# Two of the six gate projections moved from the scan to between the loads of the memory keys and values

**Profiler page.** How to read it: one execution, slowest core, us unless ns; L and a number is a source line. 1 busy time by engine, 2 the same in 40 slices (tenths; PEclk the granted TensorE clock), 3 DMA queues, 4 the chain that set the end, 5 groups by cost and what they waited for, 6 DMA issues and landing times.

```text
span 424.3 us, 5716 instructions; the slowest of 8 cores (415.0 to 424.3 us)
## 1 busy us (share of the span) xinstructions
PE 385.0 (91%) x2161; PEld 288.4 (68%) x2161; DVE 299.4 (71%) x404; ACT 222.4 (52%) x338; POOL 94.4 (22%) x81
## 2 busy tenths in 40 slices
PE   0799999899989949999999999999686999999993
PEld 0798987865669737999886666656343666666661
DVE  1786499336988903437437877499997799998894
ACT  3655433194764113454326455266663888887660
POOL 1456450210595440003005645100000000000000
PEclk9999999999998875888588888888996999999997
DMA  8983920049616049100006778969995899999971
GB/s 197 339 251 99 277 76 1 2 132 314 247 19 211 6 104 311 80 2 2 0 2 203 241 206 233 365 189 328 329 368 205 308 330 322 349 336 324 347 301 31
DMA packets 28245, 84.69 MB, mean 200 GB/s; under 512 B 7510, under 2 KB 7622, under 8 KB 28090
## 3 DMA queue, kind: packets, MB, share of 16 engines
q1 hardware_dynamic: 26842, 80.44, 57.4%
q0 software_dynamic: 1376, 3.89, 3.6%
HBM read 82.88 MB, written 1.55 MB: 199 GB/s over the span
## 4 chain that ended last, share of the span: by engine, by line
PE 69%; DVE 16%; DMA 6%; ACT 4%; SPq 3%; issue 2%; DVEq 0%; ACTq 0%
PE psum L458 45%; PE psum L561 10%; DVE ring_low L1307 4%; DVE sub_terms L1451 3%; DMA x_window<-xT 3%; PE psum L811 3%; PE psum L795 2%; PE psum L567 2%; PE psum L471 2%; SPq L915 1%; DMA inverse_T<-diag_t 1%; DVE strict_lower L1418 1%; DVE sub_t L1452 1%; DMA sub_n<-diag_n 1%; ACT ring_high L1073 1%
## 5 line engine op out<-in xcount | busy, mean ns | idle before, releaser
L1073 ACT CAST ring_high<-ring 128x1024 fp32r<-128x1024 f32 x132 | 136.8, 1049 | 60.9 <-DMA ring<-w_all 36.2
L1307 DVE TENSOR_TENSOR ring_low<-ring,ring_high 128x1024 fp32r<-128x1024 f32 x104 | 130.4, 1290 | 11.4 <-ACT ring_high L1073 7.0
L977 POOL TENSOR_TENSOR ring_low<-ring,ring_high 128x1024 fp32r<-128x1024 f32 x28 | 68.7, 2463 | 105.0 <-ACT ring_high L1073 105.0
L458 PE MATMUL psum<-x_parts_high,ring_high 128*128 128x264 f32 x128 | 38.3, 299 | 12.4 <-DVE ring_low L1307 9.8
L458 PE MATMUL psum<-x_parts_low,ring_high 128*128 128x264 f32 x128 | 37.4, 292 | 0.0
L458 PE MATMUL psum<-x_parts_high,ring_low 128*128 128x264 f32 x128 | 37.4, 292 | 0.0
L458 PEld LDWEIGHTS psum<-x_parts_high,ring_high 128*128 128x128 f32 x128 | 25.2, 197 | 13.4 <-DVE ring_low L1307 9.8
L458 PE MATMUL psum<-ring_high,x_T_high 128*80 128x512 f32 x64 | 26.3, 411 | 0.4 <-DVE x_T_low L1320 0.4
L458 PE MATMUL psum<-ring_high,x_T_low 128*80 128x512 f32 x64 | 25.9, 405 | 0.0
L458 PE MATMUL psum<-ring_low,x_T_high 128*80 128x512 f32 x64 | 25.9, 405 | 0.0
L458 PEld LDWEIGHTS psum<-x_parts_low,ring_high 128*128 128x128 f32 x128 | 25.3, 198 | 0.0
(11 more groups left out here) (393 smaller groups left out, 787.9 us busy)
## 6 DMA issues: line engine op xcount, KB each, us to landing
ring<-w_all SPq DMA_DIRECT2D x142, 512.0 KB, 8.5
ln_rows<-ln SPq DMA_DIRECT2D x4, 512.0 KB, 7.1
x_window<-xT SPq DMA_DIRECT2D x2, 528.0 KB, 9.5
mem_T<-memT POOLq DMA_DIRECT2D x1, 1024.0 KB, 11.5
x_window<-xT SPq DMA_DIRECT2D x1, 792.0 KB, 12.2
cst<-consts POOLq DMA_DIRECT2D x1, 704.0 KB, 8.8
cache_mem_k_T<-cmkT POOLq DMA_DIRECT2D x1, 512.0 KB, 5.5
cache_mem_v<-cmv POOLq DMA_DIRECT2D x1, 512.0 KB, 7.4
```

The costliest lines, as they stand in the source:

```text
L458: mm = pe.matmul(out, stands[x], moves[w], start=start and n == 0, stop=stop and n == 2)
L977: pool.tensor_tensor(ring_low[slot], ring[slot], ring_high[high % HIGHS], ALU.subtract).then_inc(sem("w_low_pool"), 1)
L1073: act.copy(ring_high[m % HIGHS], ring[PLAN[n][0]]).then_inc(sem("w_high"), 1)
L1307: dve.tensor_tensor(ring_low[slot], ring[slot], ring_high[m % HIGHS], ALU.subtract).then_inc(sem("w_low"), 1)
```

**Timings so far.**

| what | value |
|---|---|
| time, median of 3 runs | 416.98 us (416.12 to 417.43) |
| span of the profiled execution | 424.3 us on its slowest core (cores 415.0 to 424.3) |
| TensorE matmuls busy | 385.0 us, 91% |
| VectorE busy | 299.4 us, 71% |
| ScalarE busy | 222.4 us, 52% |
| GpSimd busy | 94.4 us, 22% |
| cast of a load to its high word (ScalarE), mean | 1.049 us, x132 |
| low word of a load on VectorE, mean | 1.290 us, x104 |
| low word of a load on GpSimd, mean | 2.463 us, x28 |
| HBM read | 82.88 MB, 199 GB/s over the span |

**Reference program.**

```python
qkv, a, b, z, q_s, k_s, v_s, q_x, gate_pre = split_in(x @ w_in[l])
o_g, conv_new, s_new = gdn_branch(qkv, a, b, z, conv0, s0, ...)      # chunks, triangular solve, then a scan
o_s = swa_prompt(q_s, k_s, v_s, attn_sinks[l])
mk, mv = mem_kv(mem_prompt, w_mem_kv[l])                             # mem @ w, keys | values
o_x = mem_attention(q_x, mk, mv)
gates = jnp.split(jax.nn.sigmoid(gate_pre), N_BRANCH, axis=-1)       # 3 x 1024 columns: six products of 512
merged = gates[0] * (branches[0] @ w_branch[0])
for i in range(1, N_BRANCH):
    merged = merged + gates[i] * (branches[i] @ w_branch[i])
x = layer_norm(DN_ALPHA * x + merged @ w_o, ln1_g, ln1_b)
x = layer_norm(DN_ALPHA * x + jnp.square(jax.nn.relu(x @ w_up)) @ w_down, ln2_g, ln2_b)
```

**Modification.** Gates 0 and 1 (eight loads of 24) are computed between the loads of the memory keys and values: TensorE takes a load of one and a load of the other by turns. Their results go to a place of their own in the region of the ring's second part, which has one slot fewer. The store of the diagonal blocks is issued before the load of key 3, the way back before the load of gate piece 5. The scan has less side work and fewer pieces of it in some of its gaps. The split of x's own rows is done earlier on ScalarE and VectorE.

```diff
-SLOTS, X_SLOTS, LATE_SLOTS = 3, 4, 5
+SLOTS, X_SLOTS, LATE_SLOTS = 3, 3, 5
...
+EARLY_GATES = 2
+def memory_and_gates():
+    return [load for i in range(4) for load in (("mk", i), ("gate", i))] + \
+        [load for i in range(4) for load in (("mv", i), ("gate", 4 + i))]
...
-              + [("qx", i) for i in range(4)] + [("mk", i) for i in range(4)] + [("mv", i) for i in range(4)]
-              + [("gate", i) for i in range(4 * GATES)] + [("branch", i) for i in range(12)]
+              + [("qx", i) for i in range(4)] + memory_and_gates()
+              + [("gate", i) for i in range(4 * EARLY_GATES, 4 * GATES)] + [("branch", i) for i in range(12)]
...
-    name = LOAD_ORDER[n][0]
-    return name in ("q", "z", "mk", "mv") or (name == "gate" and n % 2 == 1)
+    name, i = LOAD_ORDER[n]
+    if name == "gate":
+        return i in (2, 3) if i < 4 * EARLY_GATES else i % 2 == 1
+    return name in ("q", "z", "mk", "mv")
...
+DIAG_STORE, DIAG_BACK = LOAD_AT["mk", 3], LOAD_AT["gate", 5]
...
+        gs_early = by(new("gates_early", EARLY_GATES * 512, R_X + X_SLOTS * LOAD), EARLY_GATES)
...
-            for stop, first in ((("vs", 0), FIRST_X), (("dec", LAST), FIRST_MK), (("dv", LAST), FIRST_GATE),
+            for stop, first in ((("vs", 0), FIRST_X), (("dec", LAST), FIRST_MK), (("kk", LAST), DIAG_STORE),
+                                (("qk", 0), DIAG_BACK), (("dv", LAST), LOAD_AT["gate", 4 * EARLY_GATES]),
...
+            early_gates = [gate_job(j, pool="g") for j in range(EARLY_GATES)]
             for i in range(H):
                 w = weights("mk", i)
...
                 used(mm, "mk", i)
+                if i == 0:
+                    pe.wait_ge(*said_by("own_low"))
+                next(early_gates[0])
...
                     used(mm, "mv")
                 else:
                     used(mm)
+                next(early_gates[1])
...
-                for j in range(GATES):
-                    yield from token_job("gate", "gate", j, own, load0=4 * j)
+                for j in range(EARLY_GATES, GATES):
+                    yield from gate_job(j)
...
-                    aside(2)
+                    aside(1 if last else 2)
                     pe.wait_ge(sem("ws_out"), n)
...
-                aside(2)
+                aside(2 if n < 2 else 1)
...
-                if n == LOAD_AT["mv", 0]:
+                if n == DIAG_STORE:
...
-                if n == FIRST_GATE:
+                if n == DIAG_BACK:
                     sp.wait_ge(*said_by("sub_out"))
...
-            result("qk")
+            result("qk", more=5)
             out("qk", dve.tensor_tensor(qkd[0:OWN, :, :], heads(BANK["qk", 0])[0:OWN, :, 0:OWN], DEC[0:OWN, LAST, :, 0:OWN],
                                         ALU.mult))
+            dve.wait_ge(*said_by("own_high"))
+            dve.tensor_tensor(xop[1], xw, xop[0], ALU.subtract).then_inc(says("own_low"), 1)
```

More of the change, by code:

```diff
@@ L112 @@
 ACT_ONCE = ("wab_high", "q_out", "qtr_out", "qsilu_out", "z_out", "own_kept", "sqq_out", "ks_out", "vs_out", "softplus", "nq_out",
-            "rnq_out", "qs_out", "gexp_out", "qx_out", "qst_out", "qkt_out", "qxt_out", "own_high", "mv_out", "exp_w",
+            "rnq_out", "qs_out", "gexp_out", "qx_out", "own_high", "qst_out", "qkt_out", "qxt_out", "mv_out", "exp_w",
             "sws_out", "ms_out", "mss_out", "pt1_out", "pt2_out", "pts_out", "mpt_out", "mst_out", "o_rms")
 DVE_ONCE = ("wab_low", "qconv_out", "ab_out", "abt_out", "logits", "g_out", "gb_out", "qn_out", "gsum_out", "gdif_out",
-            "qk_out", "sub_out", "own_low", "max_w", "max_s", "max_m", "max_n", "sw_prob", "sws_prob", "m_prob", "ms_prob",
+            "qk_out", "own_low", "sub_out", "max_w", "max_s", "max_m", "max_n", "sw_prob", "sws_prob", "m_prob", "ms_prob",
             "probs_zero", "s0_decayed", "qs_s_out", "oi_out", "o_ms", "og_out")
@@ L350, in heads, with gate_rows @@
             return by(ps[b], H)
+        def gate_rows(j):
+            return (gs_early if j < EARLY_GATES else gs)[0:OWN, j, :]
         TURNED_ORDER = ([(n, 0) for n in ("ow", "ows", "om", "oms", "ogt")] + [("mtr", 0), ("mtr", 1), ("xtr", 0), ("xtr", 1)]
@@ L623, in _, with gate_job @@
             turned("qst", qstok, OWN)
+            def gate_job(j, pool="m"):
+                return token_job("gate", "gate", j, own, load0=4 * j, pool=pool)
+            early_gates = [gate_job(j, pool="g") for j in range(EARLY_GATES)]
             for i in range(H):
@@ L773, in side_work @@
                 yield
-                pe.wait_ge(*said_by("own_low"))
-                for j in range(GATES):
-                    yield from token_job("gate", "gate", j, own, load0=4 * j)
+                for j in range(EARLY_GATES, GATES):
+                    yield from gate_job(j)
             side = side_work()
@@ L1175, in _ @@
             out("qx", act.copy(qxtok[0:OWN, :], r[0:OWN, :]))
+            act.wait_ge(*said_by("own_kept"))
+            act.copy(xop[0], xw).then_inc(says("own_high"), 1)
             for t in range(NT):
@@ L1187, in _, with gate @@
                 out("mk", act.copy(mkT[:, i, :], result("mk", i)[:, 0:NMEM]))
+            def gate(j):
+                out("gate", act.activation(gate_rows(j), result("gate", j)[0:OWN, :], ACT.Sigmoid))
+            gate(0)
             result("qkt")
@@ L1192, in _ @@
             out("qxt", act.copy(qxs[:, :, 0:ST], r[:, :, CHUNK:]))
-            act.wait_ge(*said_by("own_kept"))
-            act.wait_ge(*done("qx"))
-            act.copy(xop[0], xw).then_inc(says("own_high"), 1)
             act.copy(mv[:, 0, :], result("mv"))
             out("mv", act.copy(mv[:, 1, :], ps[BANK["mv", 0] + 1]))
+            gate(1)
             def square(stage, t, dst):
@@ L1258, in _ @@
                                    ).then_inc(says("o_rms"), 1)
-                out("gate", act.activation(gs[0:OWN, j, :], result("gate", j)[0:OWN, :], ACT.Sigmoid))
+                gate(j)
             high_part("ogt")
@@ L1455, in _ @@
             last.then_inc(says("sub_out"), 1)
-            dve.wait_ge(*said_by("own_high"))
-            dve.tensor_tensor(xop[1], xw, xop[0], ALU.subtract).then_inc(says("own_low"), 1)
             for g in range(2):
@@ L1584, in _ @@
                     i, m = 2 * n + half, merged[rows, 512 * half:512 * half + 512]
-                    r, gate = result("branch", i, LOW_AHEAD if n < 2 else 1)[rows, :], gs[rows, 2 * br + half, :]
+                    r, gate = result("branch", i, LOW_AHEAD if n < 2 else 1)[rows, :], gate_rows(2 * br + half)
                     if n == 0:
```

**Predicted.** The prediction took the scan to be bound by TensorE; +16 us for the later inversion, -13.3 us saved in the scan and +1 us for stalls and the ring slot gave about 3.5 us longer: 420.5 us, range 412.5 to 426.

**Effect.** The kernel now needs 6.3% more time.

The changed kernel took 443.55 us (443.13 to 467.01), the kernel before 417.21 us on the same chip (416.12 to 417.90). The ratio is 1.0634, with a 95% interval of 1.0602 to 1.0667: 6.3% slower, where 0.8% was forecast.

A forecast was written before the change was run, and what follows sets the result against it.

The forecast's parts named there:

- 16 us for the later inversion: Around the diagonal blocks' inversion: it begins near 174 us instead of 158.7 us, extra low words add about 1 us; +16.
- 13.3 us saved: In the scan: eight gate pieces of 1.66 us each taken out save 13.3 us.
- 1 us for stalls and the ring: In the scan: 1 us allowed for TensorE waiting on a low word ahead of VectorE's addition and for the lost slot.
- The scan is bound by TensorE: In the scan: TensorE runs twelve gate matmuls in 3.32 us without a gap, so removing eight pieces saves 13.3 us.
- The keys, values 0 and 1 and gate pieces 0 to 4, loaded before the inverses go back, are done near 153 us: Before the inversion: as much TensorE work as all keys and values before; the way back is issued not before 153.4 us.
- Extra low words ahead of the substitution add about 1 us: On VectorE before the inversion: low words made ahead of its substitution add about 1 us.
- Five loads are issued only behind the way back of the inverses: Before the inversion: first lands near 159 to 160 us, words take 2.3 us, then 42 matmuls take 11.6 us.
- The strongest way to the other side, 413 us: Loads land from 156 us, clock recovers during gates, scan keeps its saving, inversion near 169 us; faster had chance 0.28.

**Why the prediction was wrong.**

The direction was right and the size far off: 420.5 us was forecast, in a range up to 426 us, and 443.55 us was measured. The terms of the forecast (16 us for the later inversion, 13.3 us saved, 1 us for stalls and the ring) add up to 3.7 us, taken as 3.5. The main cause is that three in-order engines, SyncE, VectorE and ScalarE, came to wait for the wrong thing around the inversion of the diagonal blocks. The store of the diagonal blocks stood behind the ring slot of a key load (10.3 us in the trace), the strict lower parts that it stores stood behind a low word on VectorE (4.9 us), ScalarE stood 15.1 us before a far load with finished results behind it, so that TensorE idled 16.8 us, and the return of the inverses stood ahead of five loads that TensorE needed. With these orders changed (the store and the return ahead of slot waits, the return four loads later in the order, the strict lower parts before the low word, ScalarE's look-ahead bounded) and the gates left where the change put them, the kernel took 422.2 us against some 415 us of the kernel before in that session: 1.8% longer instead of 6.3%.

- **The scan is bound by TensorE, so eight gate pieces out of it save 13.3 us, at 3.32 us for twelve matmuls: the mechanism right, the size somewhat too large.** The rate came from a profile with a clock of 0.81. At the clock of the changed kernel's scan (1.00) twelve matmuls take 2.94 us, so eight pieces are 11.8 us. Only six of the eight stood between the first and the last state product, 8.8 us at that rate; the other two stood behind the scan. With the normalisation rows loaded later, which takes a wait out of the scan, first to last state product took 50.3 us, against 58.5 us in the kernel before with the smaller ring (both at a clock of 1.00): 8.2 us saved, nearly all of the 8.8 us. In the changed kernel itself it was 57.2 us, because VectorE's step of the last block stood behind a low word of a late branch load (TensorE idled 4.1 us there, and its granted clock from 280 to 290 us was 0.68).
- **1 us for the stalls and for the lost ring slot: too small.** The kernel before, with one slot fewer and nothing else changed, took 420.6 and 423.3 us against 416.1 and 417.6 us, about 5 us, where the forecast had 1 us for both.
- **The keys, values 0 and 1 and gate pieces 0 to 4, loaded before the inverses go back, are done near 153 us, and the way back is issued by 153.4 us as before: this is the step that failed.** It assumed that the store, the substitution and ScalarE's work kept their times when loads were put between them, and had no wait for any of it. The store began at 133.7 us, not 118.5 us. The way back was issued from 162.1 to 166.3 us, the keys and gate pieces up to 3 ended at 158.3 us and the values began only at 175.7 us. The diff showed the first of the waits: the store hangs on a load, that load waits for the slot of key 0 first, and key 0 is used only after 130 us. With the store alone ahead of that wait the kernel took 439.1 us.
- **Extra low words ahead of the substitution add about 1 us: too small.** VectorE waited from 111.0 to 115.5 us for ScalarE's high word of gate piece 0 and then made its low word, all ahead of the strict lower parts, which were ready 4.9 us late. Putting the strict lower parts first, on top of the store put first, gave 3.5 us (439.1 to 435.6 us).
- **Five loads are issued only behind the way back of the inverses; the first lands some six us later, and 42 matmuls behind it the inversion begins: the gap right, the work left behind it too small.** The way back was issued by 166.3 us and ScalarE began on the first of these loads at 172.0 us, 5.7 us later; the forecast had about the same gap, from 153.4 us. From there to the inversion it took 23.1 us, where the forecast had some 14: value 0, gate piece 4 and value 1, which were to be done by then, were still to be computed. With ScalarE's look-ahead bounded, so that it takes gate 0's result out before that load, these three ran earlier, and it took 18.9 us; there TensorE also waited 3.2 us for the words of the second of the five loads, a wait that the forecast did not have, and its first sixteen matmuls behind the hole came 0.43 us apart instead of 0.23 us (granted clock 0.56 in the stretch from 170 to 180 us).
- **The strongest way to the other side, 413 us, in which the five loads overtake the small blocks and the clock recovers while the gates run: did not come.** The first of the loads was used only 5.7 us behind the way back, and the clock in the gap fell to 0.53 and 0.50 before it was 0.94 and then 1.00 again from 180 us on.

**What to carry to other kernels.**

When work moves between two waits, follow each engine's own list of instructions through that stretch, not only the busiest engine's busy time: whatever hangs on a load (a store, a look-ahead, a result taken out) also inherits that load's wait. Something that needs no slot belongs ahead of the wait for a slot, and a look-ahead must end before the first load whose issue depends on the work behind it. Taking away one such wait shows less than its length, as the next one, or a neighbour on a shared port, takes its place.

**What the runs showed of the hardware.**

A VectorE product of two SBUF operands, 66 rows of 2 numbers, took 0.16 us alone and 2.35 us while GpSimd made a low word (128 x 1024 numbers, 2.35 us and more each), and the reduction of one operand between two such products took 0.15 us in the same stretch. Each GpSimd low word that fell beside the substitution made one product take 2.1 to 2.5 us, whatever its own length (0.16 to 0.63 us), so it cost VectorE 1.5 to 2.2 us, most where the product is short: the substitution took 17 to 18 us with four of them, 22.5 and 23 us with six, 25 us with seven. The Trainium skill, SBUF — State Buffer, section "Who interferes with whom", says that VectorE and GpSimd share one pair of ports as an exclusive lock, that a VectorE instruction with two SBUF inputs contends for it with a GpSimd instruction that reads SBUF, and that one with at most one SBUF input, outside the modes that use two ports, does not. The trace agrees on both points, 2.35 us for the product and 0.15 us for the reduction.
